# Decoder layer on eight cores: gate work on GpSimd, stacked keys, F32R decay sums, spread residual products

**Profile.** The page is one execution under the profiler, slowest core; times in us unless marked ns, Lnnn a source line. Parts: engine busy times, 40 slices in busy tenths (PEclk is TensorE's granted clock), DMA queues, the critical chain, the costliest instruction groups (busy, mean ns, idle before and its releaser), DMA issues.

```text
span 700.6 us, 6587 instructions; the slowest of 8 cores (693.1 to 700.6 us)
## 1 busy us (share of the span) xinstructions
PE 575.0 (82%) x2392; PEld 371.4 (53%) x2392; DVE 559.0 (80%) x438; ACT 467.0 (67%) x411; POOL 17.9 (3%) x37
## 2 busy tenths in 40 slices
PE   9898899999889899788899667776776689776775
PEld 7686466876556665445566334444433336444443
DVE  5743998686977959989999878889788848877777
ACT  3657776675767566887676567777667728666665
POOL 1100000000010000000000000000000000000000
PEclk9999999999999899999989999999999959999999
DMA  8999989988998759999999999999999997999994
GB/s 202 323 293 314 285 253 310 297 256 243 291 342 251 231 209 289 324 342 341 339 319 320 325 324 331 344 347 342 325 335 338 348 340 256 323 351 341 345 327 167
DMA packets 34503, 213.40 MB, mean 305 GB/s; under 512 B 5773, under 2 KB 6477, under 8 KB 9976
## 3 DMA queue, kind: packets, MB, share of 16 engines
q1 hardware_dynamic: 32744, 207.23, 90.1%
q0 software_dynamic: 1728, 5.76, 3.1%
HBM read 210.97 MB, written 2.90 MB: 305 GB/s over the span
## 4 chain that ended last, share of the span: by engine, by line
DMA 33%; DVE 21%; PE 20%; ACT 10%; issue 7%; DVEq 0%; ACTq 0%
DMA raw<-in_weights 33%; DVE wl L841 16%; ACT wh L553 7%; PE bank L1220 4%; PE bank L1235 3%; PE bank L1224 2%; PE bank L1232 2%; PE bank L1246 1%; PE bank L1243 1%; PE bank L1439 1%; PE bank L1288 1%; PE bank L1262 1%; PE bank L1412 1%; PE bank L1257 0%; PE bank L1475 0%
## 5 line engine op out<-in xcount | busy, mean ns | idle before, releaser
L841 DVE TENSOR_TENSOR wl<-raw,wh 128x2048 fp32r<-128x2048 f32 x150 | 340.7, 2278 | 93.6 <-ACT wh L553 90.3
L553 ACT ACTIVATE wh<-raw 128x2048 fp32r<-128x2048 f32 (+1 forms) x149 | 282.1, 1901 | 106.1 <-DMA raw<-in_weights 79.6
L1235 PE MATMUL bank<-wl,own_s 128*104 128x512 f32 x448 | 134.3, 423 | 71.2 <-DVE wl L841 70.2
L1235 PEld LDWEIGHTS bank<-wl,own_s 128*104 128x104 f32 x448 | 72.4, 176 | 128.2 <-DVE wl L841 108.0
L1232 PE MATMUL bank<-wh,own_s 128*104 128x512 f32 x448 | 132.3, 419 | 4.9 <-ACT wh L553 4.9
L841 DVE TENSOR_TENSOR wl<-raw_more,wh 128x2048 fp32r<-128x2048 f32 x43 | 97.7, 2285 | 18.0 <-ACT wh L553 17.8
L553 ACT ACTIVATE wh<-raw_more 128x2048 fp32r<-128x2048 f32 x43 | 81.8, 1911 | 35.0 <-DMA raw_more<-in_weights 24.5
L1232 PEld LDWEIGHTS bank<-wh,own_s 128*104 128x104 f32 x448 | 74.9, 175 | 39.0 <-ACT wh L553 8.3
L1220 PE MATMUL bank<-wh,reg_x 128*128 128x512 f32 (+1 forms) x320 | 77.1, 393 | 3.0 <-ACT wh L553 2.7
L1246 PE MATMUL bank<-wl,reg_x 128*104 128x512 f32 x176 | 54.6, 435 | 21.5 <-DVE wl L841 20.9
L1220 PEld LDWEIGHTS bank<-wh,reg_x 128*128 128x128 f32 (+1 forms) x320 | 57.3, 181 | 19.9 <-issue 3.4
(11 more groups left out here) (280 smaller groups left out, 403.7 us busy)
## 6 DMA issues: line engine op xcount, KB each, us to landing
raw<-in_weights SPq DMA_DIRECT2D x148, 1024.0 KB, 14.3
raw_more<-in_weights SPq DMA_DIRECT2D x43, 1024.0 KB, 14.0
reg_h<-in_x_a SPq DMA_DIRECT2D x4, 256.0 KB, 9.1
raw<-in_weights SPq DMA_DIRECT2D x4, 256.0 KB, 9.2
reg_h<-in_x_b SPq DMA_DIRECT2D x4, 256.0 KB, 9.5
reg_s<-in_state_in POOLq DMA_DIRECT2D x2, 512.0 KB, 7.7
sample_state<-reg_s POOLq DMA_DIRECT2D x2, 512.0 KB, 11.4
qa<-in_n_a SPq DMA_DIRECT2D x1, 512.0 KB, 14.7
```

The lines of the kernel that those rows point to most:

```text
L553: nc.scalar.activation(wh[:, i % WH, cols], raw_of(i)[:, cols], ACT.Copy).then_inc(high_done, 1)
L841: tt(wl[:, i % WL, cols], raw_of(i)[:, cols], wh[:, i % WH, cols].bitcast(F32), ALU.subtract).then_inc(low_done, 1)
L1235: ins = mm(bank[b][0:STAT, :], own_s[:, slot[4 * q + k], :], lo[:, k, :], start=False, stop=(q == 3 and k == 3))
```

**Old kernel.**

| | before |
|---|---|
| median of 3 runs | 705.03 us |
| the profiled execution's own time | 702.9 us |
| its span on the slowest core | 700.6 us |
| TensorE busy | 575.0 us (82%) |
| VectorE busy | 559.0 us (80%) |
| ScalarE busy | 467.0 us (67%) |
| GpSimd busy | 17.9 us (3%) |
| HBM traffic | 305 GB/s over the span |

**Task.**

```python
u = rms_norm(x, norm_g) @ w_in                     # 2048 x 5632 in all
qa, fa, ia, ga, qb, kb, vb = split(u)
z = fa
log_f = logaddexp(log(max(lb, 1e-20)), log1p(-lb) + log_sigmoid(z))
ka = (1.0 - lb) * sigmoid(-z)
# scan over the sequence, in chunks
b = cumsum(log_f)
new_state = exp(b_last) * state + (k * exp(b_last - b)).T @ v
kb = rms_norm(kb); attention over a window of 128 keys
x = x + concat([hgrn, attention]) @ w_out
x = x + (silu(h @ w_gate) * (h @ w_up)) @ w_down   # h = rms_norm(x)
```

**Change tried.**

- `ka * (1 - lb)` and the sum of the two logarithms, for both tiles, go from VectorE to GpSimd.
- For the keys' slabs, the last rows of tile b (40 of them) get a stacked copy `keys_s` of high and low parts, as the own rows have it; each chunk then takes 3 + 2 products in place of 4 + 2. The two halves of the result are added on VectorE. `keys_s` lies where the caches and the bias are loaded later, so these loads move from slabs 16 and 17 to 21 and 22.
- The decay sums are multiplied as F32R: the logarithms are split into high (ScalarE) and low parts (VectorE), the masks are copied to F32R once.
- The four products that add x2 to the output, all before the second slab of `w_down`, are made one each at the slabs 8 to 11 of it; the four banks are begun in the order 2, 3, 0, 1.

```diff
-UP_AT = [S_FFN + u + 3 for _, u in FFN_BLOCKS]
+UP_AT = [S_FFN + u + (2 if c == NC - 1 else 3) for c, (_, u) in enumerate(FFN_BLOCKS)]
...
# sync
-                if i == 16:
+                if i == 21:
                     sp.wait_ge(s["bias_set"], 2)
                     sp.dma_start(c_k, cache_k.rearrange("b s c -> s b c")).then_inc(s["cache_in"], 16)
                     sp.dma_start(c_v, cache_v.rearrange("b s c -> s b c")).then_inc(s["cache_in"], 16)
-                k = i - 17
+                k = i - 22
...
# GpSimd
-            nc.gpsimd.memset(bias[:, :, OWN_P:OWN], 0.0).then_inc(s["bias_set"], 1)
-            nc.gpsimd.memset(s_bias, NEG).then_inc(s["bias_set"], 1)
+            nc.gpsimd.memset(keys_s[:, :, OWN:LOW].bitcast(F32), 0.0).then_inc(s["own_rest"], 1)
+            nc.gpsimd.tensor_copy(keys_s[:, :, LOW:STAT], xl[1][:, :, P - B_KEYS:P].bitcast(F32)).then_inc(s["own_rest"], 1)
...
+            pool.wait_ge(s["z_sig"], 4)
+            pool.wait_ge(s["lb_in"], 32)
+            for t in range(2):
+                mul(ka[t], ka[t], one_lb, ALU.mult).then_inc(s["k_made"], 1)
+            for t in range(2):
+                pool.wait_ge(s["ln_done"], t + 1)
+                mul(lf[t], lf[t], ln_low[t], ALU.add).then_inc(s["lf_done"], 1)
             pool.wait_ge(s["line_out"], 16)
             pool.dma_start(bias_rows, bass.AP(bias_line.tensor, 0, [[LINE, BH], [0, OWN_P], [1, LINE]]))\
...
+                if i == 16:
+                    pool.wait_ge(s["used"], end("kv"))
+                    nc.gpsimd.memset(bias[:, :, OWN_P:OWN], 0.0).then_inc(s["bias_set"], 1)
+                    nc.gpsimd.memset(s_bias, NEG).then_inc(s["bias_set"], 1)
...
# ScalarE
+                if i == 6:
+                    act.wait_ge(s["xl_done"], 8)
+                    nc.scalar.activation(keys_s[:, :, 0:OWN], xh[1][:, :, P - B_KEYS:P].bitcast(F32), ACT.Copy).then_inc(s["own_high"], 1)
+                if i == 11:
+                    act.wait_ge(s["const_in"], 16)
+                    nc.scalar.activation(masks[:, :], const[:, C_UA:C_MASK], ACT.Copy).then_inc(s["masks_set"], 1)
...
-                    nc.scalar.activation(kv_b[0:B_KEYS, :], bank[5][0:B_KEYS, :], ACT.Copy, scale=rs[0:B_KEYS, 2:3])\
-                        .then_inc(s["kv_done"], 1)
-                    act.wait_ge(s["kv_done"], 2)
+                    nc.scalar.activation(parts[0:B_KEYS, 1, :], bank[5][LOW:STAT, :], ACT.Copy).then_inc(s["kv_done"], 1)
+                if i == 18:
+                    act.wait_ge(s["kv_done"], 3)
...
-                if i == 16:
-                    act.wait_ge(s["lf_done"], 1)
-                    nc.scalar.activation(own_lf[0:LOW], lf[0][0:LOW], ACT.Copy).then_inc(s["own_lf_high"], 1)
+                if i in (15, 16):
+                    t = i - 15
+                    act.wait_ge(s["lf_done"], t + 1)
+                    nc.scalar.activation(lf_hi[t], lf[t], ACT.Copy).then_inc(s["lf_high"], 1)
+                if i == 15:
+                    nc.scalar.activation(own_lf[0:LOW], lf[0][0:LOW], ACT.Copy).then_inc(s["lf_high"], 1)
...
# VectorE
-                if i in (13, 14):
-                    t = i - 13
-                    tt(ka[t], ka[t], one_lb, ALU.mult).then_inc(s["k_made"], 1)
-                if i in (14, 15):
-                    t = i - 14
-                    dve.wait_ge(s["ln_done"], t + 1)
-                    tt(lf[t], lf[t], ln_low[t], ALU.add).then_inc(s["lf_done"], 1)
...
+                if i in (16, 17):
+                    t = i - 16
+                    dve.wait_ge(s["lf_high"], 2 * t + 1)
+                    tt(lf_lo[t], lf[t], lf_hi[t].bitcast(F32), ALU.subtract).then_inc(s["lf_low"], 1)
                 if i == 17:
...
+                    dve.wait_ge(s["kv_done"], 2)
+                    link(tt(kv_b[0:B_KEYS, :], bank[5][0:B_KEYS, :], parts[0:B_KEYS, 1, :], ALU.add))
+                    nc.vector.tensor_scalar(kv_b[0:B_KEYS, :], kv_b[0:B_KEYS, :], rs[0:B_KEYS, 2:3], None, ALU.mult)\
+                        .then_inc(s["kv_done"], 1)
...
# TensorE
+            def keys_slab(i, q, out, out_keys):
+
+                hi, lo = parts_of(i)
+                pe.wait_ge(high_done, i + PIECES)
+                for k in range(4):
+                    for x in (xh, xl):
+                        mm(out, x[0][:, 4 * q + k, :], hi[:, k, :], start=(q == 0 and k == 0 and x is xh), stop=False)
+                    mm(out_keys, keys_s[:, 4 * q + k, :], hi[:, k, :], start=(q == 0 and k == 0), stop=False)
+                pe.wait_ge(low_done, i + 1)
+                for k in range(4):
+                    mm(out, xh[0][:, 4 * q + k, :], lo[:, k, :], start=False, stop=(q == 3 and k == 3))
+                    ins = mm(out_keys, keys_s[:, 4 * q + k, :], lo[:, k, :], start=False, stop=(q == 3 and k == 3))
+                ins.then_inc(s["used"], 1)
...
# row_slab
-                for n in range(4):
+                for n in (2, 3, 0, 1):
+                    if i == S_DN and n == 1:
+                        pe.wait_ge(s["sum_done"], 6 + 2 * NC)
...
# decay_sums
-                pe.wait_ge(s["lf_done"], 2)
-                pe.wait_ge(s["kv_done"], 2)
+                pe.wait_ge(s["lf_low"], 3)
+                pe.wait_ge(s["masks_set"], 1)
+                pe.wait_ge(s["kv_done"], 3)
...
-                            ins = mm(bank[DECAY[t][n]][:, :], const[:, col:col + P], lf[of][:, BLK * n:BLK * n + BLK],
-                                     start=(j == 0), stop=(j == 1))
+                            for lg in (lf_hi, lf_lo):
+                                ins = mm(bank[DECAY[t][n]][:, :], masks[:, col - C_UA:col - C_UA + P], lg[of][:, BLK * n:BLK * n + BLK],
+                                         start=(j == 0 and lg is lf_hi), stop=(j == 1 and lg is lf_lo))
...
-                if i == S_DN + 1:
-                    x2_added()
+                if 0 <= i - S_DN - 8 < 4:
+                    x2_added(i - S_DN - 8)
...
                     if kk == 0:
-                        pe.wait_ge(s["sum_done"], 6 + 2 * NC)
+                        pe.wait_ge(s["sum_done"], 5 + 2 * NC)
```

More of the change, by code:

```diff
@@ L252, in layer_kernel @@
         own_s = sb("own_s", [P, KD, STAT], F32R)
+        with nc.sbuf_tensor("reg_hr", [P, 6, 1024], F32R) as reg_hr:
+            pass
         reg_h = sb("reg_h", [P, 6, 1024])
@@ L259, in layer_kernel @@
         reg_s0 = sb("reg_s0", [P, 1024])
+        with nc.sbuf_tensor("keys_s", [P, KD, STAT], F32R) as keys_s:
+            pass
         reg_s = sb("reg_s", [P, SB, 1024])
@@ L263, in layer_kernel @@
         parts = sb("parts", [P, 4, BLK])
+        with nc.sbuf_tensor("masks", [P, C_MASK - C_UA], F32R) as masks:
+            pass
         lv_t = sb("lv_t", [P, 2, 4 * PAIR])
@@ L297, in layer_kernel @@
         va = [reg_h[:, 2, :], reg_h[:, 5, :]]
+        lf_hi, lf_lo = (reg_hr[:, 2, :], reg_hr[:, 5, :]), (reg_hr[:, 0, :], reg_hr[:, 3, :])
         mix = reg_x[:, MORE * SLAB:MORE * SLAB + KD * STAT].rearrange("p (k t) -> p k t", k=KD)
@@ L350, in layer_kernel @@
         names = """x_in0 x_in1 x_in2 x_in3 x_in4 x_in5 x_in6 x_in7 gains_in heads_in const_in lower_in table_set table_in sink_in pad_in
-            used nat_in0 nat_in1 nat_sq nat_sum xg_done xh_done xl_done own_high own_rest first_c sums_in k_stacked sums_set own_lf_high own_lf_low ssq_done ms_done rt_done rstd_done
+            used nat_in0 nat_in1 nat_sq nat_sum xg_done xh_done xl_done own_high own_rest masks_set first_c sums_in k_stacked sums_set lf_high lf_low ssq_done ms_done rt_done rstd_done
             line_done line_copied line_out sink_spread bias_set bias_in bias_ready
@@ L966, in at @@
                     mean_square(krs[:, :, :], krs[:, :, :], HD).then_inc(s["k_ms"], 1)
+                if i == 16:
+                    dve.wait_ge(s["lf_high"], 2)
+                    tt(own_lf[LOW:P], lf[0][0:LOW], own_lf[0:LOW].bitcast(F32), ALU.subtract).then_inc(s["lf_low"], 1)
+                    dve.wait_ge(s["lf_low"], 1)
+                if i in (16, 17):
+                    t = i - 16
+                    dve.wait_ge(s["lf_high"], 2 * t + 1)
+                    tt(lf_lo[t], lf[t], lf_hi[t].bitcast(F32), ALU.subtract).then_inc(s["lf_low"], 1)
                 if i == 17:
-                    dve.wait_ge(s["own_lf_high"], 1)
-                    tt(own_lf[LOW:P], lf[0][0:LOW], own_lf[0:LOW].bitcast(F32), ALU.subtract).then_inc(s["own_lf_low"], 1)
+                    dve.wait_ge(s["kv_done"], 2)
+                    link(tt(kv_b[0:B_KEYS, :], bank[5][0:B_KEYS, :], parts[0:B_KEYS, 1, :], ALU.add))
+                    nc.vector.tensor_scalar(kv_b[0:B_KEYS, :], kv_b[0:B_KEYS, :], rs[0:B_KEYS, 2:3], None, ALU.mult)\
+                        .then_inc(s["kv_done"], 1)
                 if i == 20:
@@ L1295, in start_sums @@
                 pe.wait_ge(s["sums_set"], 1)
-                pe.wait_ge(s["own_lf_low"], 1)
+                pe.wait_ge(s["lf_low"], 1)
                 for n in range(2):
@@ L1434, in hgrn_turned, with x2_added @@
```

(14 more changed lines are left out.)

**Predicted.** Bounds: VectorE's chain from 85 to 95 us, TensorE's from 99 to 165, the weights' stream around 567.5. Gains 2.5 + 6.8 + 2.5 = 11.8 us, less about 1, give 10.8 us (1.5%): 694.5 us, range 686 to 703.

**Outcome.** New time over old: 1.0053, so slower.

The change made the kernel slower by a little: 706.02 us (median of 20 runs, 703.08 to 723.32) against 701.62 us before (median of 20, 697.89 to 724.65). The ratio, from which disturbed runs are left out, is 1.0053, 95% interval 1.0040 to 1.0067; that is 3.7 us. A gain of 10.8 us was forecast. The two profiled executions lie closer together than the medians (703.2 and 702.9 us), so sizes are taken from the ratios, and the traces tell where.

A forecast was written before the change was run, and what follows sets the result against it.

The forecast's parts named there:

- 6.8 us were credited to shorter products on TensorE: TensorE's chain from 99 to 165 us: stacked keys save 3.6 us and F32R decay sums 3.2 us, together 6.8 us.
- The step that took up to 3.5 us, in the sum 2.5 us, off VectorE's chain: Between 85 and 95 us: up to 3.5 us leave VectorE's chain, nearly full ScalarE takes some back; 2.5 us counted.
- less about 1 us for the copies added on ScalarE and the bias loads that now start later: Deduction from the summed gain of 11.8 us for added ScalarE copies and later bias loads: about 1 us, leaving 10.8.
- its strongest way to slower: Slow GpSimd arithmetic delays decay sums, bias loads hold the weights' queue: 720 us; slower by over 2% had chance 0.06.
- Stacking the keys, 3.6 us saved on TensorE's chain: TensorE's chain, 99 to 165 us: five products per chunk for six, sixteen fewer at 0.227 us each, saving 3.6 us.
- F32R decay sums, 3.2 us saved: TensorE's chain, 99 to 165 us: decay sums of 6.87 us cost 3.6 us as sixteen F32R products, 3.2 us less.
- VectorE's new subtractions and the keys' addition fall where it has room: In the stretch from 99 to 165 us: VectorE's added operations were taken to fit its free time; no cost counted.
- Spreading the products that add x2, 2.5 us: At 567.5 us: x2's half-clock block loses 3.2 us of weights' stream; over four slabs it fits TensorE's slack, 2.5 us gained.

**Why the prediction was wrong.**

The kernel became 0.53% slower (1.0053, interval 1.0040 to 1.0067), where 1.5% of gain was forecast. The main cause of the loss: the gate products and sums were put on GpSimd, where they held up VectorE and delayed the write of the bias rows. With that arithmetic back on VectorE and nothing else undone, the kernel took 698.82 us, ratio 0.9982 (0.9965 to 1.0000) to the kernel before, 0.7% (5.0 us) less than the changed one; a second kernel without it, which also issued the bias loads from GpSimd, came to 1.0022. In both, the weights' slab 60 was done at 289.2 us, against 292.9 in the changed kernel and 288.3 before. The main cause of the gain that didn't come: 6.8 us were credited to shorter products on TensorE, and they brought nothing.

- **The step that took up to 3.5 us, in the sum 2.5 us, off VectorE's chain by moving the gate work to GpSimd was wrong, in sign too.** A product of 128x1024 takes 1.22 us on VectorE and 2.38 us on GpSimd, and while GpSimd works on two SBUF inputs VectorE's own operations stand: 1.22 us became 3.41 and 3.28, and a subtraction of 2.29 us became 6.45 beside two products. In the changed kernel three of the four operations handed over cost VectorE about 2.1 us each and gave back 1.2; the first, most of which fell into a wait of VectorE, cost 0.4 us. The stretch up to slab 15, which was to get shorter, got 2.9 us longer. With this alone left in (the bias rows written early), the ratio is 1.0010 against 0.9982 without it, about 2 us, and slab 60 is done 1.1 us later. The step also took ScalarE to be nearly full there; it was busy 14.1 of 20 us from 80 to 100 us.
- **"less about 1 us for the copies added on ScalarE and the bias loads that now start later" was mis-sized, and its mechanism was another.** With the loads taken out of the weights' queue altogether the slabs of that stretch ran the same within 0.3 us, so nothing shows that their place costs time. What costs time is that GpSimd's program is worked off in order, so that the write of the bias rows, at 70.2 us before, was issued at 94.9, behind the last sum, and landed 16.7 us later. The weights' queue waited for it up to 1.8 us and then took 9.6 us to issue its first seven bias loads, against 5.9 us with the rows written early. With that write (and the small load behind it) moved ahead of the arithmetic the kernel took 700.09 us, 0.43% (3.0 us) less than the changed one. The prediction named slow arithmetic on GpSimd, VectorE slowed beside it and a weights' queue held back as its strongest way to slower, at 720 us; the parts were nearly these, the size was far smaller.
- **Stacking the keys, 3.6 us saved on TensorE's chain, was wrong in place.** The products were saved, but the four keys' slabs run from 61 to 99 us, where ScalarE and VectorE set the pace; the chain in which TensorE's products follow one another begins at 99 us. The prediction took the price from that chain and did not look up which slabs stand in it. Without the stacking the ratio was 0.9989 against 0.9982, no difference that can be told; the 1.16 us of additions on VectorE went nearly unpaid as well (0.2 us left at slab 28).
- **F32R decay sums, 3.2 us saved, were right for the products (6.87 to 3.63 us) and wrong for the path.** The low parts of the logarithms need two more operations of 1.22 us on VectorE and two copies on ScalarE just ahead of them. "VectorE's new subtractions and the keys' addition fall where it has room" is the step that failed: before the change VectorE worked 21.6 of the 22 us between 90 and 112 us (it is the third busy time of the row below). The F32R sums began 4.5 us later than F32 ones. With the F32 sums put back the ratio was 0.9975 against 0.9982: nothing gained by F32R.

```profile
90.00:112.00 22.00, 21.77 (x82) 13.72 (x81) 21.60 (x22) 17.02 (x16) 0.00 (x0) 1.00 0.79 253
```

- **Spreading the products that add x2, 2.5 us, held, on the cores that it was read from.** Done alone, it made the kernel before 0.27% faster (ratio 0.9973, 0.9959 to 0.9988), 1.9 us with an interval of 0.8 to 2.9. The block held TensorE at half the clock on three of the eight cores only, the slowest one among them, from which the prediction was read; these gained about 3 us between slabs 148 and 170, the other five, most of whose records took 589 ns in place of 1057, nothing.

Beside the forecast, in us (a minus is a gain):

| | forecast | measured |
|---|---|---|
| gate arithmetic on GpSimd | -2.5 | +2.0 |
| copies and bias loads, forecast; late bias rows, measured | +1.0 | +3.0 |
| stacked keys and F32R decay sums | -6.8 | +0.6 |
| x2's products spread | -2.5 | -1.9 |
| in all | -10.8 | +3.7 |

The measured parts are the steps between the ratios 0.9973 (x2 alone), 0.9982 (all but the arithmetic on GpSimd), 1.0010 (all, bias rows early) and 1.0053 (all), so they add up by construction, which is no check on them. The +0.6 also holds the moved loads and the other small edits. Each ratio's interval is about 0.3% wide, and the two kernels without arithmetic on GpSimd lie 0.4% apart for a reason that wasn't found, so the split between the first two lines isn't firm; that the two together made the kernel slower is.

**What to carry to other kernels.**

An idle GpSimd is no free VectorE: where VectorE was busy with operations on two SBUF tensors, GpSimd's time on such operations was taken from VectorE's (2.06 to 2.19 us of VectorE for one of 2.38 us), so price an operation that moves there at GpSimd's own duration on VectorE's chain. Before crediting a saving on one engine, look up at which time its instructions run and which engine the chain of waits names there, and what the saving needs beforehand on that engine; the decay sums, 3.2 us shorter and begun 4.5 us later, gained nothing. And when work is put into an in-order program, go through what stands behind it there: a small DMA issue, cheap by itself, may be what another queue waits for.

**What was not expected of the hardware.**

- GpSimd and VectorE take turns by whole instructions: where VectorE was first, its 1.22 us were unchanged and GpSimd's sum took 3.45 us; where GpSimd was first, VectorE's operation was longer by 2.06 to 2.19 us, a little less than one GpSimd operation (2.38 us).
- The same four f32 products of x2 took 1057 ns a record in one block at a granted clock of 0.50 (1.2 GHz) on three of the cores, and 604 ns spread over four slabs at 1.00. On core 6 the clock had fallen before the block: from 558 to 560 us TensorE was busy 0.11 of 2.00 us and the granted clock was 0.88, and from 560 to 567.4 us, with TensorE busy 3.64 of 7.40 us, it was 0.50.
- A write of 384 KB to DRAM in rows of 768 bytes took 16.7 us from issue to landing at 95 us, 13.5 us at 70 us before the change, and 9.8 us when written early in the changed kernel.
